# Key tiles of the attention taken in pairs: two tiles transposed, then both weighted with the values

**Profile.** The page is one execution under the profiler, slowest core; times in us unless marked ns, Lnnn a source line. Parts: engine busy times, 40 slices in busy tenths (PEclk is TensorE's granted clock), DMA queues, the critical chain, the costliest instruction groups (busy, mean ns, idle before and its releaser), DMA issues.

```text
span 1011.2 us, 10612 instructions
## 1 busy us (share of the span) xinstructions
PE 854.0 (84%) x4311; PEld 440.6 (44%) x4311; DVE 292.1 (29%) x791; ACT 192.0 (19%) x493; POOL 72.4 (7%) x57
## 2 busy tenths in 40 slices
PE   3799999999999999999747888888888868777874
PEld 2354444444444334345433444444444434434442
DVE  1314999822443522323332111111111101110110
ACT  4205112243344440011211011111111001100110
POOL 1000000000000000000021011111111011110110
PEclk9799999999999999999759899999999999999997
DMA  9940200622520860098729999999999999999992
GB/s 337 381 147 3 81 1 1 249 78 90 198 52 1 258 241 1 4 416 355 271 77 390 376 418 413 414 412 414 410 411 411 415 407 413 407 411 415 409 413 83
DMA packets 52634, 270.07 MB, mean 267 GB/s; under 512 B 6610, under 2 KB 9954, under 8 KB 24932
## 3 DMA queue, kind: packets, MB, share of 16 engines
q1 hardware_dynamic: 43104, 255.50, 63.2%
q0 software_dynamic: 6912, 8.41, 3.6%
q10 hardware_dynamic: 2564, 5.43, 1.4%
HBM read 265.11 MB, written 12.58 MB: 275 GB/s over the span
## 4 chain that ended last, share of the span: by engine, by line
DMA 43%; PE 41%; DVE 11%; ACT 2%; issue 2%; SPq 0%; POOL 0%; POOLq 0%; ACTq 0%; DVEq 0%
DMA ring<-in_w_expert_down 19%; DMA qk<-in_w_expert_down 8%; PE bank L883 8%; PE bank L981 6%; PE bank L1002 5%; DMA late<-in_w_expert_down 5%; DMA r<-in_w_expert_down 5%; PE bank L1074 4%; DMA hT<-in_w_expert_down 3%; DMA ring<-in_w_ada 3%; PE bank L926 3%; PE bank L773 3%; DVE late L1241 3%; DVE top L1240 3%; PE bank L950 2%; PE bank L860 2%
## 5 line engine op out<-in xcount | busy, mean ns | idle before, releaser
L1074 PE MATMUL bank<-ring,scr 128*64 128x256 f32 x1056 | 120.9, 385 | 17.9 <-ACT scr L745 11.2
L1074 PEld LDWEIGHTS bank<-ring,scr 128*64 128x64 f32 x1056 | 76.7, 139 | 62.7 <-ACT scr L745 12.7
L773 PE MATMUL bank<-con,scr 128*128 128x128 f32 x400 | 65.7, 298 | 29.1 <-DVE scr L1556 19.1
L883 PE MATMUL bank<-hT,ring 128*128 128x512 f32 x192 | 88.5, 594 | 2.1 <-ACT ring L627 2.1
L1556 DVE TENSOR_TENSOR scr<-bank,scr 128x256 f32<-128x256 f32 x32 | 13.6, 425 | 243.4 <-PE bank L1074 243.4
L860 PE MATMUL bank<-ring,hT 128*128 128x512 f32 x192 | 83.2, 593 | 0.7 <-ACT r L647 0.7
L773 PEld LDWEIGHTS bank<-con,scr 128*128 128x128 f32 x400 | 51.5, 179 | 73.3 <-issue 35.9
L500 POOL DMA_INDIRECT out_y<-scr,row_i x32 | 49.7, 1554 | 413.2 <-DVE scr L1560 274.7
L1560 DVE SCALAR_TENSOR_TENSOR scr<-bank,weights_out,bias_ada 128x512 f32<-128x512 f32 x32 | 24.0, 751 | 164.9 <-PE bank L1085 164.9
L1085 PE MATMUL bank<-ring,scr 128*64 128x512 f32 x256 | 58.5, 598 | 10.7 <-DMA ring<-in_w_expert_down 6.0
L981 PE MATMUL bank<-r,ring 128*128 128x512 f32 x128 | 56.2, 595 | 0.8 <-DVE r L1333 0.8
(11 more groups left out here) (217 smaller groups left out, 950.6 us busy)
## 6 DMA issues: line engine op xcount, KB each, us to landing
ring<-in_w_expert_gate SPq DMA_DIRECT2D x17, 2048.0 KB, 15.4
ring<-in_w_expert_up SPq DMA_DIRECT2D x16, 2048.0 KB, 15.4
ring<-in_w_expert_down SPq DMA_DIRECT2D x16, 2048.0 KB, 15.8
ring<-in_w_ada SPq DMA_DIRECT2D x9, 2048.0 KB, 15.3
qk<-in_w_expert_down SPq DMA_DIRECT2D x7, 2048.0 KB, 15.9
qk<-in_w_expert_gate SPq DMA_DIRECT2D x6, 2048.0 KB, 15.6
qk<-in_w_expert_up SPq DMA_DIRECT2D x6, 2048.0 KB, 15.7
ring<-in_w_in SPq DMA_DIRECT2D x5, 2048.0 KB, 15.8
```

The lines of the kernel that those rows point to most:

```text
L773: return nc.tensor.transpose(out, in_, ident)
L883: last = mm(GATE_BANKS[u][:, :], wide(cG[n, half])[:, k, P * d:P * (d + 1)], hT[:, k], start=k == 0, stop=k == KD - 1)
L1074: last = mm(bank[2 + n][64 * h:64 * (h + 1), 0:256], xT[:, k, SLOTS * s:SLOTS * (s + 1)], w[:, k, 256 * h:256 * (h + 1)], start=k == 0, st ...
```

**Old kernel.**

| what | before |
|---|---|
| median of 3 runs | 1009.17 us |
| profiled execution, its own time | 1012.98 us |
| span of its records | 1011.2 us |
| mean granted clock of TensorE | 0.962 of full speed |
| TensorE matmul busy | 854.0 us (84%) |
| VectorE busy | 292.1 us (29%) |
| ScalarE busy | 192.0 us (19%) |
| chain that ended last | DMA 43%, PE 41%, DVE 11% |
| L950, value products, in the chain | 2% |

**Task.**

```python
scores = jnp.where(valid[None, :, None, None, None, :], scores, -jnp.inf)
probs = jax.nn.softmax(jnp.concatenate([scores, sink], axis=-1), axis=-1)[..., :-1]
out = jnp.einsum('bnkgqs,bnskd->bnqkgd', probs.astype(v.dtype), vw)
...
scores = jnp.where(sel_valid[:, :, None, None, :], scores, -jnp.inf)
probs = jax.nn.softmax(scores, axis=-1)
out = jnp.einsum('bqkgs,bqskd->bqkgd', probs.astype(v.dtype), v_sel)
...
up = jnp.einsum('bsnw,nwd->bsnd', branches, w_branch)
gates = jax.nn.sigmoid(gate_logits.reshape(b, s, N_BRANCH, dm))
merged = jnp.sum(gates * up, axis=2)
x = x + gt_m * (merged @ w_out)
```

**Modification.** The loop over a group's tiles had the transposes, the gate product and the value products of one tile in its body. These are now two functions, and the loop takes two tiles at a time: the transposes (with the gate product) of both, then the value products of both. An odd tile at a group's end is taken alone. The other engines' programs, the buffers and all waits stay as they are.

```diff
                 if g:
                     pe.wait_ge(y_dve, g)
-                for i, t in enumerate(tiles):
+                def transposed(i):
+
                     k = tiles_to[g] + i
                     for z in range(2):
...
                         last.then_inc(pT_pe, 1)
                     gate_products(("tile", k))
+
+                def weighed(i):
+
+                    k = tiles_to[g] + i
                     for z in range(2):
                         pe.wait_ge((pT_act, pT_dve)[z], k + 1)
-                        last = mm(bank[6][64 * z:64 * (z + 1), :], vt[:, t, n, 64 * z:64 * (z + 1)],
+                        last = mm(bank[6][64 * z:64 * (z + 1), :], vt[:, tiles[i], n, 64 * z:64 * (z + 1)],
                                   pt[k % 2][:, 512 * z:512 * (z + 1)], start=i == 0, stop=i == len(tiles) - 1)
                     last.then_inc(pv_pe, 1)
+
+                for i in range(0, len(tiles), 2):
+                    pair = range(i, min(i + 2, len(tiles)))
+                    for j in pair:
+                        transposed(j)
+                    for j in pair:
+                        weighed(j)
```

**Outcome.** Change in run time: -0.46%.

The changed kernel took 1006.56 us, the median of 11 runs (1004.71 to 1007.8), beside 1010.5 us for the kernel before (11 runs, 1008.27 to 1013.99). The ratio is 0.9954 with a 95% interval of 0.9941 to 0.9966: 4.6 us less, between 3.4 and 6.0 us. Predicted were 1004.9 us, 4.3 us less than the 1009.17 us of the first 3 runs, with a range of 1003.5 to 1007.8 us. The profiled execution took 1007.8 us, its span is 1006.0 us (1011.2 us before), at the same mean granted clock of 0.962. The profiled execution of the kernel before was itself a slow one, 1012.98 us beside a median of 1010.5 us, so the 5.2 us between the two spans are not the gain.

The account below looks back on a forecast made before the run. TensorE was taken to set the time where the change acts. Three pairs without filler at 1.4 us less each give 4.2 us, gated pairs nothing, with nothing to hide it: 1004.9 us, range 1003.5 to 1007.8 us.

Parts of the forecast that it names:

- A pair of tiles without filler: Tiles 11 to 16, three pairs: each to take 4.35 us against 5.76 us, 1.4 us less, 4.2 us in all.
- The order inside: In a pair without filler: the second tile's transposes fill the wait for evictions, then four value products find their inputs there.
- The second tile's transposes: In a pair without filler: they wait for each bank's eviction and are done 2.31 us after the pair's start.
- the halves of a tile's value products overlap only in part: Tiles 11 to 16 before: second half starts late, so four matmuls take 1.61 us and not 1.08 us.
- The sum: Gain over tiles 11 to 16: 1.4 us for each of three pairs, 4.2 us.
- the pairs with gate products gain nothing: Tiles 2 to 9, four pairs: same work in another order, evictions already done, no gain.
- TensorE works without a break through tiles 0 to 9: Attention, tiles 0 to 9: a gate product between each tile's transposes and value products keeps TensorE in work.
- all that follows moves with the attention: Merging products, output projection, routing and the stream of expert weights start as much earlier, by the 4.2 us.
- The strongest rival: Second tile's transposes wait longer in gated pairs too, 0.4 us for each of seven pairs: 1012 us; slower put at 0.03.

**Why the prediction was right.**

The cause of the gain: in six of the 17 key tiles of the attention (tiles 11 to 16, in the last two of the eight groups) TensorE had no filler between the transposes and the value products, and was held to the end of VectorE's copy of the transposed bank. (Tile 10 has no filler either, but no partner, and is unchanged.) With two tiles at a time, the second tile's transposes fill that time. With pairs in these six tiles alone the stretch from the first tile's transposes to the first merging product went from 134.62 to 130.35 us, 4.27 us of the 5.32 us that the whole change gains there. And with a product of no use added to each of these tiles in the old order, 5.2 us of work made the stretch only 0.11 us longer: the hole is real. The kernel took 1006.56 us beside 1010.5 us before, 4.6 us less by the ratio (3.4 to 6.0 us), where 1004.9 us and 4.3 us less had been forecast.

Point by point:

- A pair of tiles without filler was to take 4.35 us against 5.76 us, 1.4 us less for each of three pairs. Measured: 4.36 us for the last pair, and 4.27 us less for the three together. The order inside was as laid out: 0.25 us of wait moved ahead of the second tile's transposes, and the value products then start with the evicted banks at hand or coming in time. That the pair's time came out to 0.01 us is in part luck. The second tile's transposes were to be done 2.31 us after the start of the pair, and the value products started at 2.46 us; the products were to take 2 x 1.01 to 1.08 us, and all eight records took 1.89 us. The two misses of some 0.15 us cancel.
- That the halves of a tile's value products overlap only in part was put down as part of the loss. It is a symptom rather than a second cost. With both evictions awaited before the first product the four recorded matmuls took 1.08 us in place of 1.61 us, yet the tile took 2.98 us and not 2.88 us. What counts is when VectorE's copy ends: the next transposes start 1.06 us behind it in the order before. The sum went by the ends of the copies, so this reading did not hurt it. The Trainium skill, page "TensorE: Matmul & The Clock Gate", Part 3 (Packing small matmuls), says that matmuls on different tiles of the array run concurrently; the trace agrees for the two halves of 64 columns, four records of 0.59 to 0.64 us in 1.08 us.
- That the pairs with gate products gain nothing was the step that failed. They gain 0.16 us in the first and 0.30 us in each of the other three, 1.05 us with pairs in these tiles alone. Transposes behind a gate product took 0.87 us against 1.02 us behind value products, and eight value records in a row 1.89 us against 2.04 us in two fours: a turn from 64-column to 128-column matmuls and back goes with about 0.15 us each way, and a pair saves one turn in each direction. (That the width of the matmuls is what costs it was not tested by itself.) The same saving of 0.15 us on the value products is part of the 1.4 us of the pairs without filler. That TensorE works without a break through tiles 0 to 9 holds within the tiles; between groups it waits up to 1.4 us, before and after alike. The first pair gives 0.14 us back, as its second gate product waits for ScalarE to empty the gates' bank.
- That all that follows moves with the attention holds for the order of the work, but not to the last microsecond for its time. In both profiles of the changed kernel the output projection took 22.56 us, not 20.87 us, as the clock fell to 1.2 GHz at its start: 5.32 - 1.69 = 3.6 us, inside the measured 3.4 to 6.0 us. So two unforeseen terms, +1.05 us and -1.69 us in these two executions, stood beside the sum and partly cancelled, which is luck. This fall came in 4 of 8 profiles: in both of the changed kernel, in one of two of the kernel with pairs in tiles 11 to 16 alone, and in that with pairs in tiles 2 to 9 alone. It came in none of the three kernels that take one tile at a time. The idle time ahead of it was 2.1 us with the fall and without. As one and the same kernel showed both, pairing alone does not bring it; whether pairing makes it more frequent, eight profiles can't tell.
- Of the 1.7 us between the forecast time and the measured one, 1.3 us is the kernel before, whose median was 1009.17 us over 3 runs and 1010.5 us over the 11 beside the change. That is no step of the argument.
- The strongest rival, that the second tile's transposes wait longer in the pairs with gate products as well (1012 us in all), did not come: in each, ScalarE's and VectorE's copies were over when the gate product ended.

What stays open: with pairs in tiles 11 to 16 alone the stretch is 4.27 us shorter, but the kernel only 2.0 us (0.8 to 3.1), and 2.2 us (0.8 to 3.6) when run again. Adding pairs in tiles 2 to 9, worth 1.05 us in the stretch, brings it to 4.1 to 4.6 us, though by themselves these gave no gain that can be told from zero (0.6 us slower, between 1.3 us faster and 2.4 us slower). The profiled executions alone don't show the missing 2 us: behind the first merging product all eight last 644.0 to 645.8 us, and that of the kernel before is longer than its stretch explains, as its attention started 0.79 us or more later than in any other. One estimate fits all: if every execution of a kernel with pairs lost the 1.69 us of the output projection and none of the others did, the gains would be 4.27 - 1.69 = 2.6 us, 1.05 - 1.69 = -0.6 us, and 5.32 - 1.69 = 3.6 us, each inside its measured interval. But one of the five profiles of kernels with pairs had no fall, and no trace shows the other executions, so this is argued and not shown.

**What to carry to other kernels.**

A transpose, its eviction and the product that reads it form a chain that ends on the slower of the two evictions; where nothing else is at hand, the next tile's transposes are the filler, and two buffers are enough for it. Look first which tiles have filler already: here three pairs without it gave 4.27 us and four with it 1.05 us. Idle time as the profile shows it may understate the hole, when matmuls that could overlap fill it one after another: in a tile 0.25 us were shown as idle, and 0.86 us of added work fitted in. And time gained in one stretch is not yet time of the kernel: here 4.27 us of the stretch were seen as some 2 us.

**What the runs showed of the hardware that was not expected.**

- Two matmul streams on the two 64-column halves of the array overlap only if both inputs are there: four recorded matmuls took 1.08 us then, and 1.61 us when the second half's input came later.
- A turn between matmuls of 128x64 and 128x128 went with some 0.15 us at full clock: eight transposes took 1.02 us behind value products and 0.87 us behind a gate product, and eight value records took 1.89 us in a row and 2.04 us in two fours.
- After the same idle time of 2.1 us, and the same merging products before it, the granted clock stayed at 2.4 GHz in four profiles and fell to 1.2 GHz for part of the next 6 us in four, for 1.69 us of time. In one kernel both were seen.
- With one tile at a time and both waits ahead of the value products, the granted clock fell to 0.52 behind six short idle pieces (3.9 us in all, none over 0.88 us), and not behind single ones of 1.38 us.
